# Layer one's opening re-ordered: modulation products first, x asked for later, tables widened before the squares, squarings on GpSimd

## What was changed

Six edits, all in layer one's opening. (1) TensorE runs the modulation products of ada 0, 1 and 2 ahead of the first statistics matmul, and ada 3 after it. (2) SyncE asks for x tile 0 only once the block ada 0 has landed, with the small constants ahead of it; `ident` and `gfin` move to the end. (3) The wait of the coefficient broadcast (the loads `sb_arena<-acoef`, one 128 KB piece for each of 8 groups, on SyncE's queue) becomes "copied" instead of "powers". (4) The eight squarings move from VectorE to GpSimd for layer one, right after it has issued the load of S 0, with `bias_b` as scratch; the scan and the bias load wait for them. (5) ScalarE expands two state tables and one feature table ahead of the squares of tile 0; VectorE makes four feature tables ahead of the first norm instead of two. (6) The first state table after `b_bar` (tau 1) no longer waits for an expansion on ScalarE.

```diff
...
     const_ld = sig("const_ld")
+    late_const = sig("late_const")
     cs_ld = sig("cs_ld")
...
             N = ("n1", 0)
+            for b in range(3):
+                ada(0, b)
             stat(N, 0)
-            for b in range(4):
-                ada(0, b)
+            ada(0, 3)
             slots = [weights(("S", 0, 0))]
...
         def square(rr, ii):
-            last()
-            tt(sml(18)[:, 0:32], rr, rr, ALU.mult)
-            tt(sml(19)[:, 0:32], ii, ii, ALU.mult)
-            tt(sml(20)[:, 0:32], rr, ii, ALU.mult)
-            last()
-            tt(rr, sml(18)[:, 0:32], sml(19)[:, 0:32], ALU.subtract)
-            ts(ii, sml(20)[:, 0:32], 2.0, ALU.mult)
+            t = [sml(18 + i)[:, 0:32] for i in range(3)]
+            last()
+            tt(t[0], rr, rr, ALU.mult)
+            tt(t[1], ii, ii, ALU.mult)
+            tt(t[2], rr, ii, ALU.mult)
+            last()
+            tt(rr, t[0], t[1], ALU.subtract)
+            ts(ii, t[2], 2.0, ALU.mult)
...
             h.tensor_copy(out=A8I, in_=a_i[:, 0:32]).then_inc(dve_done.sem, dve_done.one())
-            for _ in range(3):
-                square(A8R, A8I)
-            yield
-            last()
-            h.tensor_copy(out=ABR, in_=A8R).then_inc(dve_done.sem, dve_done.one())
-            h.tensor_copy(out=ABI, in_=A8I).then_inc(dve_done.sem, dve_done.one())
-            for i in range(5):
-                square(ABR, ABI)
-                if i == 1:
+            dve_done.now["copied", l] = dve_done.n
+
+        def powers():
+
+            for i in range(8):
+                if i == 3:
+                    last()
+                    h.tensor_copy(out=ABR, in_=A8R).then_inc(dve_done.sem, dve_done.one())
+                    h.tensor_copy(out=ABI, in_=A8I).then_inc(dve_done.sem, dve_done.one())
+                square(*((A8R, A8I) if i < 3 else (ABR, ABI)))
+                if i in (2, 4):
                     yield
...
                 yield from coefficients()
+                if l:
+                    yield from powers()
                 yield
...
                     (sr, si), (o_r, o_i) = ((v[2], v[3]), (v[0], v[1])) if tau % 2 else ((v[0], v[1]), (v[2], v[3]))
-                    e.wait_ge(act_done, act_done.at(("wc", l, hf, tau - 2)))
+                    if tau > 1:
+                        e.wait_ge(act_done, act_done.at(("wc", l, hf, tau - 2)))
                     last()
...
         N = ("n1", 0)
-        norm_a(N, UP, 0)
         e.wait_ge(const_ld, const_ld.at("all"))
...
         advance(for_features, 1)
+        norm_squares(N, UP, 0)
+        advance(for_features, 1)
+        norm_root(N, UP, 0)
+        advance(for_features, 1)
         norm_b(N, UP, 0)
-        advance(for_features, 2)
+        advance(for_features, 1)
         norm_squares(N, UP, 1)
...
         norm_b(N, UP, 1)
-        advance(for_features, 2)
+        advance(for_features, 1)
         norm_squares(N, UP, 2)
...
                 e.wait_ge(sp_st, sp_st.at(l - 1))
+            else:
+                e.wait_ge(pool_done, pool_done.at(("powers", 0)))
             last()
...
         def v_finish(l):
+            e.wait_ge(late_const, late_const.at("all"))
             e.wait_ge(act_done, act_done.at(("vq", l, 1, 16)))
...
         advance(for_states, 4)
-        advance(for_features, 2)
+        advance(for_features, 4)
         e.wait_ge(const_ld, const_ld.at("all"))
...
         norm(N, UP, 0)
-        advance(for_features, 2)
+        advance(for_features, 1)
         s_evac(0, 0, 4)
...
         s_evac(0, 4, 8)
-        advance(for_features, 2)
+        advance(for_features, 1)
         norm(N, UP, 2)
...
                 e.wait_ge(dve_done, dve_done.at(("mix", l - 1, 7, 4)))
+            else:
+                e.wait_ge(pool_done, pool_done.at(("powers", 0)))
             h.dma_start(out=bias_b[:].rearrange("p h t -> p (h t)"), in_=bsp[l].to_broadcast([128, 512])).then_inc(
...
             e.wait_ge(h0_ld, h0_ld.at(l))
-            e.wait_ge(dve_done, dve_done.at(("powers", l)))
+            e.wait_ge(dve_done, dve_done.at(("copied", l)))
...
+        def first_powers():
+
+            t = [bias_b[:].rearrange("p h t -> p (h t)").bitcast(F32)[:, 32 * i:32 * i + 32] for i in range(3)]
+            e.wait_ge(dve_done, dve_done.at(("copied", 0)))
+            for i in range(8):
+                rr, ii = (A8R, A8I) if i < 4 else (ABR, ABI)
+                o_r, o_i = (A8R, A8I) if i < 3 else (ABR, ABI)
+                tt(t[0], rr, rr, ALU.mult)
+                tt(t[1], ii, ii, ALU.mult)
+                tt(t[2], rr, ii, ALU.mult)
+                tt(o_r, t[0], t[1], ALU.subtract)
+                tt(o_i, t[2], t[2], ALU.add, ("powers", 0))
+
         def after_issue(key):
             name, l, b = key
+            if key == ("S", 0, 0):
+                first_powers()
             if key == ("V", l, 0):
...
         h.dma_start(out=c_sb, in_=cT.rearrange("(k p) n -> p k n", p=128)).then_inc(cs_ld.sem, cs_ld.dma("cs"))
+        for o, i in ((vec_sb[:], vecs.rearrange("l p n -> p l n")), (msk[:], msk_d)):
+            h.dma_start(out=o, in_=i).then_inc(const_ld.sem, const_ld.dma("all"))
+        e.wait_ge(w_ld[0], w_ld[0].at(("ada", 0, 0)))
         h.dma_start(out=xt(0), in_=cols(xT3, 0)).then_inc(x_ld[0].sem, x_ld[0].dma("first"))
-        for o, i in ((vec_sb[:], vecs.rearrange("l p n -> p l n")), (msk[:], msk_d), (ident[:], ident_d), (gfin_sb[:], gfin)):
-            h.dma_start(out=o, in_=i).then_inc(const_ld.sem, const_ld.dma("all"))
         e.wait_ge(ac_st, ac_st.at(0))
-        e.wait_ge(dve_done, dve_done.at(("powers", 0)))
+        e.wait_ge(dve_done, dve_done.at(("copied", 0)))
         for g in range(8):
...
         h.dma_start(out=xt(2), in_=cols(xT3, 2)).then_inc(x_ld[2].sem, x_ld[2].dma("first"))
+        for o, i in ((ident[:], ident_d), (gfin_sb[:], gfin)):
+            h.dma_start(out=o, in_=i).then_inc(late_const.sem, late_const.dma("all"))
         e.wait_ge(x_ld[2], x_ld[2].at("first"))
...
```

## The computation

```python
mod = silu(c) @ w_ada[l] + b_ada[l]           # six parts: sh1, sc1, gt1, sh2, sc2, gt2
h = rmsnorm(x, g_norm1[l]) * (1 + sc1) + sh1
pu, pv, ps, pga, pgb = split(h @ w_in[l])     # 1024 -> 5 x 1024
a_bar = exp(lam * exp(log_dt))                # 64 groups x 64 states, complex
b_bar = ((a_bar - 1) / lam) * b
hs = scan(a_bar, ps @ b_bar)                  # over positions; samples start from a given state
y_b = glu(gelu(re(hs @ c) + d_skip * ps))
y_a = gelu(pu) * (tril(w_s) @ rmsnorm(gelu(pv), g_v) + b_s)
x = x + gt1 * ((sigmoid(pga) * y_a + sigmoid(pgb) * y_b) @ w_out)
x = x + gt2 * (relu((rmsnorm(x, g_norm2) * (1 + sc2) + sh2) @ w_ff1) ** 2 @ w_ff2)
```

## The kernel as it stood

| | before |
|---|---|
| time, median of 3 runs | 2055.62 us (2055.32 to 2055.7) |
| profiled execution, its own time | 2054.78 us |
| span of its slowest core | 2053.2 us |
| PE / DVE / ACT / POOL busy over the span | 94% / 60% / 45% / 8% |
| PE / DVE / ACT / POOL busy, 0 to 160 us, sum of the 10 us windows | 83.4 / 120.2 / 100.1 / 11.8 us |
| mean DMA rate over the span | 84 GB/s |
| DMA rate in 10:20 / 20:30 / 30:40 / 40:50 / 50:60 us | 253 / 172 / 183 / 169 / 125 GB/s |

### Its profile

How to read it: one execution, slowest core, us unless ns; L and a number is a source line. 1 busy time by engine, 2 the same in 40 slices (tenths; PEclk the granted TensorE clock), 3 DMA queues, 4 the chain that set the end, 5 groups by cost and what they waited for, 6 DMA issues and landing times.

```text
span 2053.2 us, 38289 instructions; the slowest of 8 cores (2039.0 to 2053.2 us)
## 1 busy us (share of the span) xinstructions
PE 1926.4 (94%) x13577; PEld 1063.7 (52%) x13608; DVE 1233.3 (60%) x2671; ACT 922.7 (45%) x1871; POOL 156.0 (8%) x203
## 2 busy tenths in 40 slices
PE   1687999999999999999999899998999999999997
PEld 0244445554555555555555544554555555555554
DVE  6877888962664475576462588885366324343457
ACT  3865743454466334334066584445437530302113
POOL 1001101001000111011000100100000000000000
PEclk9889999999999999999999999999999999999998
DMA  9734544317541566776446321201753142222114
GB/s 182 165 102 95 66 60 57 63 56 145 91 112 27 84 107 120 124 134 112 74 144 163 55 43 22 42 26 59 153 123 82 21 63 42 42 41 37 27 21 166
DMA packets 156459, 171.87 MB, mean 84 GB/s; under 512 B 7728, under 2 KB 151216, under 8 KB 156144
## 3 DMA queue, kind: packets, MB, share of 16 engines
q0 software_dynamic: 91728, 99.40, 31.9%
q1 hardware_dynamic: 33184, 51.76, 7.9%
q10 hardware_dynamic: 31360, 18.26, 3.4%
HBM read 225.32 MB, written 32.96 MB: 126 GB/s over the span
## 4 chain that ended last, share of the span: by engine, by line
PE 75%; DVE 13%; issue 6%; ACT 3%; DMA 3%; DVEq 0%; POOL 0%; ACTq 0%; POOLq 0%; SPq 0%
PE ps L346 55%; PE ps L347 8%; DVE sb_arena L1267 8%; PE ps L494 3%; PE ps L565 3%; PE ps L587 2%; PE ps L474 2%; DVE sb_bB L1267 1%; DMA sb_wts<-w_ada 1%; PE ps L368 1%; DMA sb_wts<-w_in 1%; PE ps L357 1%; ACT sb_hb L1004 1%; DVE sb_bB L1502 1%; ACT sb_arena L669 0%
## 5 line engine op out<-in xcount | busy, mean ns | idle before, releaser
L346 PE MATMUL ps<-sb_hb,sb_wts 128*128 128x416 bf16 (+2 forms) x4461 | 902.0, 342 | 30.2 <-DVE sb_bA L1360 13.8
L346 PEld LDWEIGHTS ps<-sb_hb,sb_wts 128*128 128x128 bf16 x4480 | 432.2, 99 | 382.0 <-issue 50.3
L1334 DVE SCALAR_TENSOR_TENSOR sb_x<-ps,sb_mod,sb_x 128x416 f32<-128x416 f32 (+1 forms) x400 | 248.2, 642 | 161.4 <-PE ps L347 160.6
L346 PE MATMUL ps<-sb_bA,sb_wts 128*128 128x416 bf16 (+1 forms) x1680 | 332.3, 338 | 1.3 <-ACT sb_bA L1155 1.3
L346 PE MATMUL ps<-sb_bB,sb_wts 128*128 128x416 bf16 (+1 forms) x1680 | 332.3, 338 | 0.9 <-DVE sb_x L1334 0.9
L1039 ACT ACTIVATE sb_tb<-ps 128x416 bf16<-128x416 f32 (+1 forms) x320 | 157.1, 514 | 340.4 <-PE ps L347 320.7
L346 PEld LDWEIGHTS ps<-sb_bB,sb_wts 128*128 128x128 bf16 x1680 | 164.2, 98 | 129.6 <-issue 1.2
L346 PEld LDWEIGHTS ps<-sb_bA,sb_wts 128*128 128x128 bf16 x1680 | 163.8, 98 | 129.1 <-issue 1.5
L347 PE MATMUL ps<-sb_hb,sb_wts 128*128 128x416 bf16 (+3 forms) x640 | 218.1, 341 | 0.1
L1004 ACT ACTIVATE sb_hb<-sb_x 128x416 bf16<-128x416 f32 (+1 forms) x200 | 95.5, 535 | 173.4 <-DVE sb_x L1334 153.1
L1267 DVE TENSOR_TENSOR sb_arena<-sb_arena,sb_s5c 128x1024 f32<-128x1024 f32 (+2 forms) x152 | 150.3, 997 | 14.7 <-DVE sb_arena L1267 0.5
(11 more groups left out here) (158 smaller groups left out, 1740.8 us busy)
## 6 DMA issues: line engine op xcount, KB each, us to landing
sb_wts<-w_ff POOLq DMA_DIRECT2D x64, 512.0 KB, 8.5
sb_wts<-w_ada POOLq DMA_DIRECT2D x48, 512.0 KB, 10.2
sb_wts<-w_in POOLq DMA_DIRECT2D x40, 512.0 KB, 10.1
sb_x<-xT SPq DMA_DIRECT2D x8, 1664.0 KB, 18.8
sb_wts<-tctab POOLq DMA_DIRECT2D x16, 640.0 KB, 4.2
xs<-sb_x SPq DMA_DIRECT2D x4, 1664.0 KB, 6.2
sb_x<-xs SPq DMA_DIRECT2D x4, 1664.0 KB, 18.9
yT<-sb_x SPq DMA_DIRECT2D x4, 1664.0 KB, 6.2
```

The lines of the kernel that those rows point to most:

```text
L346: h.matmul(bank[:, 0:tn], lhsT=wts[:, s, k, 128 * mm:128 * mm + 128], rhs=bufk(src, k, t0, tn), start=(k == 0), stop=False)
L1334: done(h.scalar_tensor_tensor(out=x[:, m, 0:hc], in0=p[:, 0:hc], scalar=mod[:, gate + m, 0:1], in1=x[:, m, 0:hc], op0=ALU.mult, op1=ALU.ad ...
```

## On the chip

Run time stayed within half a per cent, up by 0.49%.

The changed kernel takes 2064.37 us (median of 14 runs), the kernel before 2055.66 us beside it: 8.7 us more, ratio 1.0049 with the 95% interval [1.0032, 1.0066]. The ratio leaves a few disturbed runs out. It is slower; the forecast was 2049.6 us.

What follows compares the result with a forecast made beforehand. The prediction took VectorE to bound the first 160 us and TensorE the rest; of at most 13.6 us off VectorE's path, about 6 us would land because data come no faster, giving 2049.6 us, range 2043.5 to 2057.

Steps and rivals of the forecast that it cites:

- the gain: Layer one's opening: feature tables, begun at 42.79 us before, start at about 38 to 40, so 3 to 5 us sooner.
- the 2.83 us wait: VectorE's wait for ScalarE before the first state table in the opening; the forecast took all 2.83 us as removed.
- The sum: Forecast's total saving at the end of the opening: about 6 us, out of at most 13.6 us.
- the sentence on the other side: Opening, slower case: broadcast behind x tile 0, feature tables near 50 us, first norm some 8 us later, about 2063 us; slower 0.13.
- x tile 1 some 4 to 7 us sooner: Opening's loads: early modulation products free slots sooner, so x tile 1 comes 4 to 7 us sooner, not 10.
- The wait before the second norm: VectorE's 3.23 us wait in the opening for a root whose x tile was late; it should shrink.
- the third norm: In the opening, paced by x tile 2 behind the S 1 load; moves with x tile 1, no size of its own.
- x tile 0 ahead of the broadcast: SyncE's queue: broadcast behind x tile 0's 1664 KB, so feature tables begin at about 38 to 40 us, not 32.5.
- what the opening saves is kept to the end: After the first 160 us TensorE bounds the kernel, and the opening's whole saving, about 6 us, was taken to last.

## Review

### Why the prediction was wrong

The forecast was about 6 us faster, 2049.6 us with a range of 2043.5 to 2057; the change made the kernel slower by 0.49%, 2064.4 us.

**The main cause of the slowdown** is the new order around the first norm. Two more feature tables of about 4 us each were put ahead of it on VectorE, and on ScalarE the squares of tile 0 were put behind the first of them. All feature tables wait for the coefficient broadcast, and before the change the squares, the statistics and the root of tile 0 were done by 29.5 us in the mean of the cores, as the broadcast was being asked for. Afterwards both sides of the first norm stood behind the broadcast: the norm starts at 63.3 us in the mean of the cores instead of 52.9, and the first S matmul at 69.2 instead of 58.9. The 10.4 us are about the two added tables (8.5 us in the trace of one core, 53.83 to 62.33) and the tables' later beginning (2.1 us). Half of that delay is made up by the end of the opening: the state matmuls start 5.2 us late. With only this order put back, in the changed kernel, the first norm started at 54.7 us, the state matmuls at 157.2 us (157.9 before the change), and the ratio to the kernel before fell from 1.0049 to 1.0012, which is 7.6 us.

**The step that failed first: the gain.** The forecast let 3 to 5 us of VectorE's saving through, with the feature tables at 38 to 40 us. They began at 45.1 us, 2.1 us later than before. VectorE was relieved as forecast, of the squarings' 7.5 us and more than half of the 2.83 us wait, and then waited 11.4 us for the broadcast. The profile before had the warning: in four of its eight cores VectorE already waited 0.3 to 0.7 us for that broadcast, so VectorE and the broadcast were level there, and relieving VectorE alone could bring little. With VectorE relieved alone, in the kernel before, the tables began 0.9 us sooner and the ratio was 1.0006 [0.9995, 1.0016]: no gain.

**The step that was left out: the price of the order.** The sum had no term for the two tables moved ahead of the first norm. That price was named only in the sentence on the other side, as part of about 8 us and of a time of 2063, which came close to the 2064.4 measured. But there it hung on tables beginning near 50 us, 7 us late, and those 7 us with two tables of about 4 us each would have moved the norm by some 15 us, not 8. With the tables at 45 us the norm moved by 10.4. That the time came so near is luck in part.

**x tile 1 some 4 to 7 us sooner: wrong.** It was asked for at 56.9 us in the mean instead of 57.4. The S 0 block, which it follows, was requested 5.3 us sooner (29.5 instead of 34.8 us) and needed 4.8 us longer (27.4 instead of 22.6 us until x tile 1 was asked for). The forecast's own argument, that the transfers were busy for the first 50 us and the bytes the same, should have been followed to its end.

**The wait before the second norm, and the third norm.** The forecast let the one shrink and the other come sooner. VectorE's wait for the root before the second norm did vanish (1.8 us in the mean before the change, 3.23 in the core that the forecast read), but VectorE came to that norm 8.2 us later. The third norm started 5.6 us later, not sooner, and after a wait of 2.3 us that had not been there.

**x tile 0 ahead of the broadcast: right in kind, small in size.** For this the forecast set the feature tables at 38 to 40 us and not sooner. With x tile 0 asked for at once the tables began at 41.8 us instead of 45.1 and the state matmuls 3.2 us sooner; the ratio was 1.0031 against 1.0049, with intervals that meet. With both reorders put back, the order around the first norm and the request for x tile 0, the kernel took 2054.82 us, ratio 1.0008 [0.9996, 1.0019].

**What keeps the broadcast** was settled only in part. My first explanation, its round trip through DRAM, fell: asked for 11 us sooner without the round trip (from other rows, of the same size), it landed only 0.5 us sooner, near 44.6 us. With the weight blocks after the second one held back until it had landed, the tables began 6.4 us sooner, at 38.7 us. In the changed kernel GpSimd's queue moved 1.18 MB of weights beside it between 31 and 45 us; with the blocks held back it moved none while the broadcast was in transit (28 to 39 us). So the broadcast shares its way with the weight blocks. This is what the Trainium skill says on the page "DMA: Bandwidth & Descriptors", section "Issuing engines are not separate DMA queues": transfers started from different engines end on the same 16 DMA engines and interleave there. The trace agrees: the blocks are GpSimd's and the broadcast SyncE's, and holding the one moved the other by 6.4 us.

**What stays open:** the last microseconds behind the opening. The forecast took it that what the opening saves is kept to the end. With VectorE relieved alone, and with both reorders put back, the state matmuls start 2.8 us sooner than before, and neither kernel is measurably faster. By the one trace of each, they are still about 2.5 us ahead at 600 us, in the mean of the cores, and 0.5 and 1.1 us ahead at the end, so most of the lead is lost after 600 us, and the forecast's step is not borne out. Why it is lost was not tried, and the trace of the kernel before is of an execution 2 us longer than its other runs in the mean of the cores, so a part of the lead may be that execution's.

### What to carry to other kernels

Before time is taken off a busy engine, look at what the next instruction on it would wait for, on all cores: a wait of half a microsecond in a few of them says that a second limiter is level with the first. Work that needs no late input (here the squares, the statistics and the root of the first norm) belongs ahead of work that does, and widening what stands behind a late transfer delays everything queued after it, whatever engine time was saved. While many transfers are under way, as in the first 50 us here, asking sooner may bring almost nothing (0.5 us for 11 us here); what moved the broadcast was asking for something else at another time: x tile 0 sooner (about 3 us), or the weight blocks later (6.4 us).

### What the runs showed of the hardware

- A broadcast of eight 128 KB pieces landed at nearly the same time, whether it was asked for at 20.1 us or at 31.0 us (the tables that waited for it began at 44.6 and 45.1 us in the mean), while weight blocks and x tile 0 were in transit.
- A 1664 KB x tile took 20.9 us (asked for at 18.83 us, changed kernel) and 21.3 us (asked for at 1.54 us, kernel before) among the first weight blocks; the tile asked for at 57.06 us took 9.8 us.
- The eight squarings took 7.5 us on VectorE and 18.9 us on GpSimd (30.96 to 49.82 us in the changed kernel), off the path. By the profile GpSimd's 128x32 operations took 237 to 255 ns while VectorE stood still (34 to 45 us) and 503 to 728 ns once VectorE made its 128x512 tables (from 45.35 us).
